# Reading the third weight of an expert block without waiting for a gather: a one-line change to a DMA order

### What is the reference?

```python
dest = pstarts[eid_s] + (jnp.arange(na) - starts[eid_s])
xpad = jnp.zeros((cap, d), h.dtype).at[dest].set(xt[tok_s])
...
def block_ffn(args):
    xb, e = args
    return (jax.nn.silu(xb @ w1[e]) * (xb @ w3[e])) @ w2[e]
```

### What was edited?

One wait less on SP.

SP no longer waits for the first gather before it issues the read of `W13[1][1]`. The other waits of that step stay, and nothing else in the program differs.

```diff
             sp.wait_ge(full[b], n + 1)
             sp.wait_ge(ssx_ok, 4 * NTT)
             sp.wait_ge(spill, 32)
-            sp.wait_ge(xg_in[0], FADD + 16)
             load13(slice(1, 2), 1, 1)
```

### Where does the old version spend its time?

The page is one execution under the profiler, slowest core; times in us unless marked ns, Lnnn a source line. Parts: engine busy times, 40 slices in busy tenths (PEclk is TensorE's granted clock), DMA queues, the critical chain, the costliest instruction groups (busy, mean ns, idle before and its releaser), DMA issues.

```text
span 2398.8 us, 33897 instructions
## 1 busy us (share of the span) xinstructions
PE 2225.1 (93%) x13339; PEld 1248.6 (52%) x13339; DVE 788.0 (33%) x1289; ACT 448.3 (19%) x788; POOL 401.1 (17%) x589
## 2 busy tenths in 40 slices
PE   8999999999999999999998888898888888888887
PEld 4577778885555456444444444344443444434443
DVE  6799684356333314111111111111111111111114
ACT  3544352115222221000000000000000000000002
POOL 4022223331422001111111111101011111111110
PEclk9999999999999999999999999999999999999999
DMA  6588869873321466999999999999999999999998
GB/s 191 115 171 181 184 135 215 168 162 108 99 81 56 141 272 258 411 428 424 426 427 424 427 426 425 428 425 426 428 424 429 425 426 427 425 426 427 424 426 366
DMA packets 237801, 760.83 MB, mean 317 GB/s; under 512 B 36024, under 2 KB 173564, under 8 KB 193948
## 3 DMA queue, kind: packets, MB, share of 16 engines
q1 hardware_dynamic: 174008, 710.29, 73.9%
q0 software_dynamic: 54016, 42.00, 9.7%
q10 hardware_dynamic: 9700, 7.45, 1.0%
HBM read 753.23 MB, written 47.19 MB: 334 GB/s over the span
## 4 chain that ended last, share of the span: by engine, by line
PE 50%; DMA 42%; DVE 7%; issue 1%; ACT 0%; ACTq 0%; DVEq 0%; SPq 0%; POOL 0%; POOLq 0%
DMA big<-in_moe_w 40%; PE ps L3045 12%; PE ps L2689 11%; PE ps L2756 7%; PE ps L3076 4%; DVE big L1546 3%; PE ps L2656 3%; PE ps L2922 2%; DMA big<-in_norm_final 1%; PE ps L3061 1%; PE ps L2843 1%; PE ps L3029 1%; PE ps L2823 1%; PE ps L2704 1%; DVE big L1700 1%
## 5 line engine op out<-in xcount | busy, mean ns | idle before, releaser
L3045 PE MATMUL ps<-big 128*64 128x384 f32 x4096 | 697.1, 495 | 93.8 <-DMA big<-in_moe_w 83.6
L3045 PEld LDWEIGHTS ps<-big 128*64 128x64 f32 x4096 | 298.7, 139 | 498.5 <-issue 364.7
L3076 PE MATMUL ps<-big 128*64 128x512 f32 x1536 | 390.9, 664 | 51.0 <-DVE big L2378 51.0
L2689 PE MATMUL ps<-big 128*128 128x256 f32 x1792 | 393.8, 380 | 2.6 <-DVE big L1678 2.6
L2689 PEld LDWEIGHTS ps<-big 128*128 128x128 f32 x1792 | 338.6, 190 | 60.5 <-issue 12.5
L2374 DVE TENSOR_SCALAR big<-ps,scal 128x384 f32<-128x384 f32 x64 | 39.6, 618 | 690.8 <-PE ps L3045 690.8
L3076 PEld LDWEIGHTS ps<-big 128*64 128x64 f32 x1536 | 115.5, 151 | 279.5 <-issue 219.0
L2383 DVE SCALAR_TENSOR_TENSOR big<-ps,scal,big 128x512 f32<-128x512 f32 x128 | 90.2, 747 | 397.8 <-PE ps L3076 397.8
L1463 ACT ACTIVATE big<-ps,scal 128x384 f32<-128x384 f32 x64 | 37.2, 581 | 793.7 <-PE ps L3045 769.0
L1033 POOL COPY scal<-slots 128x3 f32 (+1 forms) x64 | 11.9, 187 | 907.4 <-DVE big L2383 892.1
L2756 PE MATMUL ps<-big 128*128 128x512 f32 x320 | 153.5, 610 | 0.9 <-ACT big L1216 0.7
(11 more groups left out here) (446 smaller groups left out, 1780.8 us busy)
## 6 DMA issues: line engine op xcount, KB each, us to landing
big<-in_moe_w SPq DMA_DIRECT2D x187, 3072.0 KB, 38.4
big<-in_w_in SPq DMA_DIRECT2D x96, 512.0 KB, 4.8
big<-in_w_in POOLq DMA_DIRECT2D x32, 512.0 KB, 7.9
big<-big POOLq DMA_DIRECT2D x16, 512.0 KB, 5.1
big<-in_w_out SPq DMA_DIRECT2D x8, 1024.0 KB, 5.5
big<-y_rows SPq DMA_DIRECT2D x8, 1024.0 KB, 27.9
big<-in_moe_w SPq DMA_DIRECT2D x4, 1536.0 KB, 23.4
big<-in_x SPq DMA_DIRECT2D x4, 1024.0 KB, 8.4
```

The lines of the kernel that those rows point to most:

```text
L2689: last = nc.tensor.matmul(o, w[:, k, :], side[:, k, :], start=(k == 0 and b in (0, 1, 5)), stop=(k == 7), skip_group_check=True)
L3045: last = nc.tensor.matmul(ps[2 + w][B * g:B * g + B, 0:FF], xT[k][:, j, B * g:B * g + B], W13[k][w][:, NJ * g + j, :], start=(j == 0), sto ...
L3076: last = nc.tensor.matmul(ps[5 + q][B * g:B * g + B, :], hid[k][:, m, :], W2[k][:, m, 512 * n:512 * n + 512], start=(m == 0), stop=(m == F ...
```

### How long did it take before?

| what | value |
|---|---|
| median of 3 runs | 2401.65 us (2401.45 to 2402.31) |
| the profiled execution | 2401.06 us |
| its span, first to last instruction | 2398.8 us |
| outside the span | 2.3 us |
| mean granted TensorE clock | 0.973 of full speed |
| PE busy | 2225.1 us (93%) |
| read from HBM, written to it | 753.23 MB, 47.19 MB |

### What was expected?

The prediction took one continuous stream of DMA reads to bound the kernel from the expert part on. Late gather 4.4 plus clock 1.4 less forgiveness 0.9 gave 2401.65 + 4.9 = 2406.5 us, range 2401.5 to 2409.5.

### Faster or slower?

Change in run time: +0.14%.

The changed kernel takes 2405.70 us, the kernel before 2402.47 (medians of 22 runs each, taken in turn): a ratio of 1.0014, 95% interval 1.0008 to 1.0020, so 1.9 to 4.8 us slower. One run of the kernel before took 5252.78 us and is left out of the ratio. The prediction was 2406.5 in a range of 2401.5 to 2409.5, against the 2401.65 of its three runs. The direction and the range were right. The profiled execution took 2404.14 us with a span of 2401.9, 3.1 us more than the span before.

What follows compares the result with a forecast made beforehand.

Steps and rivals of the forecast that it cites:

- What bounds the kernel, and the two sides of the wait: From the expert part, continuous reads set the end; the removed wait leaves engines empty for 4.7 us but frees the gather.
- The gather held until the read is through: Main case, chance 0.45: block 0's first gather lands at 937.7 instead of 933.3 us, 4.4 us late.
- the lag behind the last packet: Time from the first gather's last packet to its semaphore: taken as 0.7 us, bounds 0 to 1.1.
- The rival of turns packet by packet: Gather and read alternate packets; gather lands at 936.5, 3.2 us late, time 2405.3; chance 0.25 including quicker cases.
- The rival of a gather held for the loop's 10.4 us: First gather lands at 940.3, 7.0 us late; time 2409.2 us; chance 0.17.
- The clock: After idling 5.9 us before block 0's transposes, PE restarts at half clock, costing 1.4 us.
- The forgiveness: The read at 957.98 us (w2 of block 2) had waited anyway, so 0.9 us of lateness costs nothing.
- rival G: For added PE lateness before block 0's transposes: no forgiveness, the full 4 to 5 us slower; no chance given.
- the sum "4.4 + 1.4 - 0.9": Late first gather plus half clock at PE's restart less the stream's forgiveness: 4.9 us later.

Runs made afterwards that it cites:

- Experiment 5: Changed kernel with 8 more filler matmuls in PE's pause at 922 to 924 us and 16 more ahead of block 0's transposes: 2405.61 us, ratio 1.0011.
- experiment 8: Changed kernel with four memsets on GpSimd ahead of the first gather, to issue it later: 2406.56 us, ratio 1.0014.
- experiment 4: Changed kernel with an unused 3 MB HBM-to-HBM copy issued right behind the early read: 2413.94 us, ratio 1.0049.
- 12: Changed kernel with 8 more filler matmuls in PE's first pause and 25 more ahead of block 0's transposes: 2405.67 us, ratio 1.0010.
- 1: Changed kernel timed and profiled again with no edit: 2405.40 us, ratio 1.0011.
- experiment 2: Kernel before with 26 more filler matmuls ahead of block 0's transposes, no transfer touched: 2406.48 us, ratio 1.0019.
- 6: Kernel before with 8 more filler matmuls in the pause at 922 to 924 us and 4 more ahead of block 0's transposes: 2400.67 us, ratio 0.9988.
- 9: Kernel before with 8 more filler matmuls in the first pause and 4 more ahead of block 0's transposes, timed again: 2400.48 us, ratio 0.9990.
- 3: Kernel before with 3 of 8 column groups of the read issued early, the other 5 behind the first gather: 2403.12 us, ratio 1.0005.

### Why was the prediction right, and where it was off?

**What bounds the kernel, and the two sides of the wait: right.** The hole of 4.7 us was filled and reappeared, larger, behind the gather, and the shift doesn't grow along the stream. Here is the chain of the changed kernel, far down the stream (start, duration, what):

```profile
1542.24 41.29 DMA big<-in_moe_w
...
2272.04 40.71 DMA big<-in_moe_w
```

The same two reads start at 1539.60 and 2269.23 us in the profile of before, 2.6 and 2.8 us earlier. It isn't one constant shift, though: the 17 reads from 1359.90 us on that stand on both chains start between 0.9 and 4.4 us later.

**The gather held until the read is through: right in its time, only partly in its mechanism.** At kept clock the first gather took 8.3 us (predicted 7.8) and PE was 4.8 to 4.9 us late (24.26 against 19.39 to 19.50; predicted 4.4). The difference is the lag behind the last packet, 0.7 in the sum: the engines ran dry at about 936.4 in the changed kernel (0.20 of two microseconds) and the gather landed at 937.62, so 1.2. What delays the gather shows in the packets of the two queues, q1 for SP's reads and q0 for POOL's transfers, in a microsecond each (packets, MB, share). The changed kernel at 934 and at 935 us:

```profile
q1 hardware_dynamic: 37, 0.45, 106.5%
...
q0 software_dynamic: 180, 0.15, 47.0%
q1 hardware_dynamic: 18, 0.04, 9.6%
```

Experiment 5 at 938 us, and the loop of the kernel before at 1336 us:

```profile
q1 hardware_dynamic: 30, 0.36, 83.7%
q0 software_dynamic: 30, 0.05, 13.9%
...
q1 hardware_dynamic: 34, 0.39, 93.7%
q0 software_dynamic: 34, 0.02, 5.7%
```

The gather's first packet comes late: about 1.6 us after the issue on empty engines (before and 8), but 4.1 to 4.4 us in experiments 4, 5 and 12, where the read was still running then, and about 3.1 us in the changed kernel and in 1, when the read ended. From then on the two queues move packet for packet. So in 5 and 12 some 40 packets of the gathers went beside the end of the read, and the gather was not strictly held until the read was through. It landed 2.2 to 2.5 us after the read's last full packets in these two, in 1 and in the changed kernel; when its packets began, at most 2 us of the read were left. The rival of turns packet by packet had the rule right and the start wrong: it let the packets begin at 931.5, 1.6 us after the issue, and so had the landing at 936.5, which is 22.4 from zero against the 24.1 to 24.2 measured. The prediction read the loop's 10.4 us as several packets of the read for one of the gather; the loop's own packets, 34 and 34, say one for one. Why the first packet comes late is open. The rival of a gather held for the loop's 10.4 us is excluded by the agreement of the landings in the changed kernel, 1, 5 and 12.

**The clock: the term was 1.4, and in the changed kernel's two profiles it was 0.** Where half clock did come behind the pause, the time from the transposes to the first release of block 0 is 5.13 us in experiment 5 and 5.23 in 8, against 3.72 in the changed kernel, so 1.4 to 1.5 more. But behind the tables, where the prediction had already taken off the wait for DVE, only 0.8 and 0.9 of it are left: the second half of block 0's up starts 12.48 and 12.57 us after the transposes, against 11.67 (in 4, after a pause of 13.94 us, 13.26). So 1.4 was too much for these two. And PE's idle time ahead of the transposes was 1.69 us in the changed kernel, not 5.9: the half clock had come before the gather instead, and stretched the filler up to it.

**The forgiveness: wrong.** The sum took off 0.9 us because the read of 957.98 us seemed to have waited that long. The profiles show none: the end goes with the release one for one. So rival G of experiment 2 had the stream right: that 5.7 us of lateness came to 3.8 there is the clock again. What made 5.0 us of lateness into 3.3 at the release in the changed kernel's profile is that block 0's last matmuls ran at full clock there, 5.37 us, and at half clock in the profile of before: 1.7 us by the clock, which the prediction had counted as part of the base. This half clock comes in some executions and not in others: 6 and 9 are one program, and only the profile of 6 has it. Why the wait that the read's landing showed is worth nothing to the end wasn't followed up.

**What was missing: the kernel before pays for the clock, too.** The sum went from one profile of before, in which the clock was kept ahead of the gather. Experiments 3 and 2 have the same code up to the gather's index tile as before, apart from transfers, and show half clock there, wholly or in part. So do the changed kernel, 1 and 8; of the seven profiles without fillers in that pause only before and 4 kept the clock. The fillers of 6 and 9 make the kernel before 2.1 and 2.9 us faster; those of 5 and 12 leave the changed one where it was. With the clock kept ahead of the gather in both, the change costs 4.9 us by the medians of 6 and 5 and 5.2 by 9 and 12, about PE's lateness of 4.8 to 4.9; without fillers 3.2. The step of the prediction that failed is thus the sum "4.4 + 1.4 - 0.9": its late gather is 4.8 to 4.9, its clock term belongs on the other side, as some 2 us that the kernel before loses ahead of the gather and the changed one hides behind the read, and its forgiveness is about nothing. That the old sum came out near the 4.9 us with the clock kept is chance: a lag too short, a clock cost that didn't come and a forgiveness that isn't there cancelled. The 2 us are the difference of medians; no profile of the kernel before itself, of which there is one, has the half clock ahead of the gather, so that this is what its executions lose is argued from 2, 3, 6 and 9, and how often it comes is open.

### What carries over to other kernels?

A bulk read that is issued just ahead of a small indirect transfer delays that transfer: here its first packet came up to 2.8 us later, and after that it got one packet for each of the read's until the read was through. So a read that nobody needs yet belongs behind a transfer on which the next releases hang, even where the DMA engines lie empty meanwhile. Empty engines in a DMA-bound kernel are worth filling only if the next reads don't depend on the work that the filling delays. And a single profile's base can be a lucky one: if the clock falls in some executions, count the fall in both kernels before you count it in the changed one.

### What did the runs show of the hardware?

- A gather beside a read on SP's queue starts late and then takes turns. The first gather took 3.4 to 3.5 us on empty engines (before, experiments 6, 8 and 9), 5.6 when issued 4.4 us before the engines ran dry (changed kernel), 8.3 when issued 6.6 us before it (experiment 5), and 15.8 with 3 MB of HBM-to-HBM copy behind the read (experiment 4). Its first packet came about 1.6 us after the issue on empty engines (before, experiment 8) and 4.1 to 4.4 us after it beside a running read.
- Once both queues had packets, they moved one for one: 30 and 30 in a microsecond of experiment 5, 11 and 11 in one of experiment 4, 34 and 34 in one of the loop. The Trainium skill, "DMA: Bandwidth & Descriptors", section "Queues, rings and completion order", states a round robin between queues at packet granularity, and these traces agree with it.
- The granted clock fell to 0.50 (1.2 GHz) after PE had been idle for only 2.0 us, and stayed there for about 10 us, although PE was then busy nearly all the time with small matmuls and fillers (changed kernel, experiments 1 and 3; in 2 and 8 it stayed for 3.4 us). In the profiles of before and of experiment 4, the same pause left it at 1.00. Eight more fillers ahead of that pause, which filled it, kept the clock at 1.00 up to the gather's issue in all seven profiles that had them.
